# MoBA block sums of a two-layer hybrid decoder: the addition of picked blocks moved from VectorE to GpSimd

## The diff under test

A middle block is multiplied by its picks from PSUM into a new SBUF buffer `share` (float32, 4 x 65 for each of the two heads, at two places 21,664 bytes apart) by VectorE. GpSimd adds `share` into `summed`. Banks 4 and 5 are freed by the multiplication for a middle block, by `v_sum` for first and last ones. The multiplication waits until GpSimd has added the share before it; the last block's addition waits until GpSimd has added all shares of the unit; GpSimd's addition waits for the multiplication, for the first block's write and for its own addition before. `picked` becomes bfloat16 and 7 blocks wide, so that the memset for block 7 falls away (4 of 16), and the picks are announced by the comparison and the memset each.

```diff
-        picked = [sb(T0 + 12288 + i * 1024, (4, 8, 8), F32) for i in range(2)]
+        picked = [sb(T0 + 12288 + i * 448, (4, 8, 7), BF16) for i in range(2)]
+        share = sb(T0 + 13184, (4, 65), F32)
+        share_step = (34848 - 13184) // 4
...
+                mid = 0 < t[5] // 2 < 2 * t[3] + 1
+                n_part += mid
+                n_sum += not mid
+                part_no[t], sum_no[t] = n_part, n_sum
...
+        def shares():
+            return bass.AP(share.tensor, share.offset, [list(share.ap[0]), [share_step, 2], [65, 4], [1, 65]])
...
-                if t in block_no:
-                    free[4] = free[5] = ((v_sum, block_no[t]),)
+                if t in part_no:
+                    free[4] = free[5] = ((v_sum, sum_no[t]), (v_part, part_no[t]))
...
-                own = bass.AP(a.tensor, a.offset + 16 * p + b, [list(a.ap[0]), [8, 2], [64, 4], [0, 65]])
-                m = block_no[t]
+                own = bass.AP(a.tensor, a.offset + 14 * p + b, [list(a.ap[0]), [7, 2], [56, 4], [0, 65]])
+                m = part_no[t]
                 if b == 0:
-                    if m > 1:
+                    if sum_no[t] > 1:
                         dve.wait_ge(v_quot, unit_no[t])
                     e.tensor_tensor(out=summed, in0=acc(65), in1=own, op=ALU.mult).then_inc(v_sum, 1)
                 elif b < 2 * s + 1:
-                    e.tensor_tensor(out=acc(65), in0=acc(65), in1=own, op=ALU.mult).then_inc(v_part, 1)
-                    dve.wait_ge(v_part, part_no[t])
-                    dve.wait_ge(v_sum, m - 1)
-                    e.tensor_tensor(out=summed, in0=acc(65), in1=summed, op=ALU.add).then_inc(v_sum, 1)
+                    if m > 1:
+                        dve.wait_ge(g_sum, m - 1)
+                    e.tensor_tensor(out=shares(), in0=acc(65), in1=own, op=ALU.mult).then_inc(v_part, 1)
                 else:
-                    dve.wait_ge(v_sum, m - 1)
+                    dve.wait_ge(g_sum, m)
                     e.tensor_tensor(out=summed[:, :, 2:4], in0=acc(65)[:, :, 2:4], in1=summed[:, :, 2:4],
                                     op=ALU.add).then_inc(v_sum, 1)
...
                     e.tensor_scalar(out=picked[s % 2][:, tq, :, 0:nb], in0=rkv, scalar1=2.5, scalar2=None,
-                                    op0=ALU.is_lt).then_inc(v_q, 1)
-                    e.memset(picked[s % 2][:, tq, :, nb:nb + 1], 1.0).then_inc(v_pick, 1)
+                                    op0=ALU.is_lt).then_inc(v_pick, 1 if nb < 7 else 2)
+                    if nb < 7:
+                        e.memset(picked[s % 2][:, tq, :, nb:nb + 1], 1.0).then_inc(v_pick, 1)
...
+            def gather(t):
+
+                if t in part_no and 0 < t[5] // 2 < 2 * t[3] + 1:
+                    pool.wait_ge(v_part, part_no[t])
+                    pool.wait_ge(v_sum, sum_no[t])
+                    if part_no[t] > 1:
+                        pool.wait_ge(g_sum, part_no[t] - 1)
+                    e.tensor_tensor(out=summed, in0=shares(), in1=summed, op=ALU.add).then_inc(g_sum, 1)
...
+                elif kind in ('sw', 'mo'):
+                    prev.append(t)
+                elif kind == 'scores':
+                    while len(prev) > 2:
+                        gather(prev.pop(0))
+                elif kind == 'attend':
+                    while prev:
+                        gather(prev.pop(0))
```

More of the change, by code:

```diff
@@ L435, in build_program @@
                                                            sem('v_mx'), sem('v_co'), sem('v_u'), sem('v_dn'))
-        g_nsq, v_h, g_t1, g_dest = sem('g_nsq'), sem('v_h'), sem('g_t1'), sem('g_dest')
+        g_nsq, v_h, g_t1, g_dest, g_sum = sem('g_nsq'), sem('v_h'), sem('g_t1'), sem('g_dest'), sem('g_sum')
         NV, NUNIT = 16, 32
@@ L452, in build_program @@
                 first_step.setdefault(t[2], n_step - 1)
-        block_no, part_no, n_block, n_part = {}, {}, 0, 0
+        part_no, sum_no, n_part, n_sum = {}, {}, 0, 0
         for t in step_no:
             if t[0] == 'mo' and t[3] >= 2 and t[5] % 2 == 1:
[L457 to L460, removed]
+                mid = 0 < t[5] // 2 < 2 * t[3] + 1
+                n_part += mid
+                n_sum += not mid
+                part_no[t], sum_no[t] = n_part, n_sum
         unit_step, unit_at = {}, {}
@@ L943, in quotient @@
                     e.reciprocal(out=rcp[u % 2], in_=rcp[u % 2]).then_inc(v_rcp, 1)
-                elif t in block_no:
-                    dve.wait_ge(v_sum, block_no[t])
+                elif t in part_no:
+                    dve.wait_ge(v_sum, sum_no[t])
                     e.reciprocal(out=rcp[u % 2], in_=summed[:, :, :, 64]).then_inc(v_rcp, 1)
@@ L951, in quotient @@
                 rows = bass.AP(rows.tensor, rows.offset, [list(rows.ap[0]), [64, 2], [128, 4], [1, 64]])
-                top = summed[:, :, :, 0:64] if t in block_no else acc(64)
+                top = summed[:, :, :, 0:64] if t in part_no else acc(64)
                 e.tensor_tensor(out=rows, in0=top, in1=bc(rcp[u % 2], 3, 64), op=ALU.mult).then_inc(v_quot, 1)
@@ L959, in block @@
                 dve.wait_ge(p_pv, step_no[t] + 1)
-                dve.wait_ge(v_pick, 8 * l + 4 * (s - 1))
+                dve.wait_ge(v_pick, 2 * (8 * l + 4 * (s - 1)))
                 a = picked[s % 2]
-                own = bass.AP(a.tensor, a.offset + 16 * p + b, [list(a.ap[0]), [8, 2], [64, 4], [0, 65]])
-                m = block_no[t]
+                own = bass.AP(a.tensor, a.offset + 14 * p + b, [list(a.ap[0]), [7, 2], [56, 4], [0, 65]])
+                m = part_no[t]
                 if b == 0:
-                    if m > 1:
+                    if sum_no[t] > 1:
                         dve.wait_ge(v_quot, unit_no[t])
@@ L1117, in dve_program @@
                         o = prev.pop(0)
-                        if o in block_no:
+                        if o in part_no:
                             block(o)
@@ L1141, in dve_program @@
                     nb = (s * 4 + tq) // 2
-                    base = 3 * n
+                    base = 2 * n
                     gs = gsb[n % 2]
@@ L1203, in pool_program @@
             its = {}
+            prev = []
+            def gather(t):
[5 more added lines that the diff above has]
+                    e.tensor_tensor(out=summed, in0=shares(), in1=summed, op=ALU.add).then_inc(g_sum, 1)
             def wdma(dst, src, s_):
```

## The program it belongs to

```python
k_mean = jnp.mean(kb.astype(jnp.float32), axis=3)
gate = jnp.einsum('bhsd,bhnd->bhsn', qh.astype(jnp.float32), k_mean)
qblk = jnp.arange(S) // L
past = jnp.arange(nblk)[None, :] < qblk[:, None]
gate = jnp.where(past[None, None], gate, NEG_INF)
_, sel = lax.top_k(gate, topk)
...
p = jax.nn.softmax(jnp.concatenate([s_sel, s_own], axis=-1), axis=-1).astype(v.dtype)
return (jnp.einsum('bhqtl,bhqtld->bhqd', p_sel, vg)
        + jnp.einsum('bhql,bhld->bhqd', p_own, v_own))
```

## Where the time went without the edit

| | us |
|---|---|
| median of 3 runs | 2312.77 |
| lowest, highest of these | 2188.16, 2466.64 |
| the profiled execution | 2177.78 |
| its span (slowest core, first to last instruction) | 2176.1 |
| span of the fastest core in it | 2169.5 |
| busy: TensorE, VectorE, ScalarE, GpSimd | 1953.6, 1221.2, 899.1, 318.4 |

### Its profile

One profiled execution on the slowest core, in us unless ns is written; L12 is line 12 of the kernel. 1 busy time (PEld: TensorE's weight loads), 2 busy tenths in 40 slices (PEclk: granted clock), 3 DMA queues, 4 the chain that ended last, 5 costly groups with the idle time before them and its releaser, 6 DMA issues.

```text
span 2176.1 us, 36156 instructions; the slowest of 8 cores (2169.5 to 2176.1 us)
## 1 busy us (share of the span) xinstructions
PE 1953.6 (90%) x12348; PEld 898.2 (41%) x12348; DVE 1221.2 (56%) x2040; ACT 899.1 (41%) x1326; POOL 318.4 (15%) x331
## 2 busy tenths in 40 slices
PE   1687968988989999999998997898898999999999
PEld 0233433434434444444444443343343444444444
DVE  4576855666656644444465686566665664444444
ACT  2465654555644311111245576355564431111110
POOL 1345710000003000000113483000000300000000
PEclk9799979999999999999999998999999999999999
DMA  9717570101028338360612036010102810404012
GB/s 190 185 28 125 102 132 1 40 7 34 2 68 131 54 59 136 59 107 1 125 60 84 25 69 113 15 40 2 39 2 69 131 25 1 78 1 78 1 44 112
DMA packets 34016, 139.96 MB, mean 64 GB/s; under 512 B 4400, under 2 KB 4528, under 8 KB 25520
## 3 DMA queue, kind: packets, MB, share of 16 engines
q0 software_dynamic: 15408, 85.14, 24.3%
q1 hardware_dynamic: 18432, 52.52, 7.6%
HBM read 203.90 MB, written 18.87 MB: 102 GB/s over the span
## 4 chain that ended last, share of the span: by engine, by line
PE 77%; DVE 10%; issue 6%; ACT 3%; DMA 2%; POOL 1%; DVEq 0%; ACTq 0%; SPq 0%; POOLq 0%
PE PS L540 77%; DVE SB L1162 1%; ACT SB L846 1%; DMA SB<-w_ada 1%; DVE SB L1073 1%; DMA SB<-pos 1%; DVE PS L969 1%; POOL SB L1264 1%; DVE SB L989 1%; DVE SB L928 1%; DVE SB L985 1%; DVE SB L953 0%; DVEq L65 0%; DVE SB L1101 0%; PE PS L688 0%
## 5 line engine op out<-in xcount | busy, mean ns | idle before, releaser
L540 PE MATMUL PS<-SB 128*128 128x512 bf16 (+3 forms) x12092 | 1941.2, 323 | 213.2 <-ACT SB L807 39.3
L540 PEld LDWEIGHTS PS<-SB 128*128 128x128 bf16 x12092 | 884.0, 98 | 1258.8 <-issue 439.4
L846 ACT ACTIVATE SB<-PS 128x1024 bf16<-128x1024 f32 (+3 forms) x382 | 328.9, 915 | 200.2 <-PE PS L540 199.2
L859 ACT ACTIVATE SB<-PS 128x512 f32<-128x512 f32 x256 | 151.9, 596 | 592.3 <-PE PS L540 586.1
L1183 DVE SCALAR_TENSOR_TENSOR SB<-PS,SB 128x512 bf16<-128x512 f32 x256 | 176.2, 691 | 278.1 <-ACT SB L859 277.8
L1191 DVE SCALAR_TENSOR_TENSOR SB<-PS,SB 128x512 f32<-128x512 f32 x256 | 192.1, 750 | 207.7 <-PE PS L540 206.7
L1264 POOL TENSOR_TENSOR SB<-SB 128x512 bf16<-128x512 f32 x64 | 66.7, 1075 | 775.5 <-PE PS L540 680.2
L1215 POOL TENSOR_TENSOR SB<-SB 128x512 f32<-128x512 bf16 x104 | 130.8, 1262 | 160.7 <-DVE SB L921 153.8
L1162 DVE SCALAR_TENSOR_TENSOR SB<-SB,PS 128x512 f32<-128x512 f32 x128 | 87.7, 685 | 111.4 <-PE PS L540 89.5
L853 ACT ACTIVATE SB<-PS 128x512 f32<-128x512 f32 x128 | 76.4, 597 | 143.9 <-PE PS L540 143.6
L824 ACT ACTIVATE SB<-SB 128x512 bf16<-128x512 f32 x96 | 67.5, 722 | 100.4 <-DVE SB L1073 100.2
(11 more groups left out here) (72 smaller groups left out, 534.1 us busy)
## 6 DMA issues: line engine op xcount, KB each, us to landing
SB<-w_ada POOLq DMA_DIRECT2D x40, 512.0 KB, 10.5
SB<-w_in POOLq DMA_DIRECT2D x16, 1024.0 KB, 21.6
SB<-w_up POOLq DMA_DIRECT2D x16, 1024.0 KB, 17.5
SB<-w_down POOLq DMA_DIRECT2D x16, 1024.0 KB, 23.1
SB<-x SPq DMA_DIRECT2D x4, 2048.0 KB, 17.2
SB<-x SPq DMA_DIRECT2D x32, 256.0 KB, 2.8
xsp<-SB SPq DMA_DIRECT2D x4, 2048.0 KB, 8.4
SB<-xsp SPq DMA_DIRECT2D x32, 256.0 KB, 3.1
```

Source lines behind the costliest of these rows:

```text
L540: return e.matmul(o, w, r, start=start, stop=stop)
L846: e.activation(out=Pb[i % 4][:, :, q0:512], in_=bank(sc, (2, 512))[:, :, q0:512], func=AF.Exp, scale=SCALE).then_inc(a_exp, 1)
L859: e.activation(out=sqs[n % 2], in_=m_bank['up', n], func=AF.Square).then_inc(a_usq, 1)
```

## A guess before measuring

TensorE was taken as the bound, idle at most 44 us in the affected stretches; bank waits 2.4, masks 6.1 and 0.5 for cgc/cob sum to 9.0 us, less a third: 2177.8 - 6 = 2172 us, range 2160 to 2200.

## Measured

The edit hardly moved the run time (-0.33%).

The changed kernel takes 0.9967 of the time before (95% interval 0.9956 to 0.9978): 2174.85 us against 2185.02, medians of 20 runs each. In some executions of either kernel the cores of one die, or of both, run at a lower granted clock and the time is some per cent longer; the ratios in this document leave these out, so they differ from those of the medians. In us 0.9967 is 7.2 less on 2180; forecast were 6 less, and beside the forecast time of 2172 stands a profiled execution of 2175.1, with a span of 2173.6.

The account below looks back on a forecast made before the run.

Parts of the forecast that it names:

- The price of the addition: GpSimd's 80 additions of 128x520 float32: 1.29 us each, 103 us in all, upper end 2.6 us.
- B: Rival: GpSimd's additions cost up to 2.6 us, delaying the last block's addition 1.3 us at 16 unit ends; 2196 us; chance 0.11.
- The race after E: After the multiplication's end (E), VectorE's second mask starts at E+0.12, ahead of GpSimd's addition at E+0.15 at the earliest.
- Rival A: GpSimd's addition slips between the two masks, making the second chunk's values 0.45 us later at 14 places; 2181 us; chance 0.20.
- The mask term: At unit ends the masks no longer stand behind VectorE's addition: 3.05 us a layer, 6.1 us in both.
- the third taken off for ScalarE: A third of the 9.0 us sum removed, since an earlier TensorE meets ScalarE's exponentials and tanh; leaves 6 us.
- the 0.5 for `cgc` and `cob`: About 0.5 us gained from cgc and cob results that stand behind VectorE's removed addition L972.
- hidden, but just: The last block's addition, 1.85 us after the multiplication's end, would find the last GpSimd addition done at about 1.5 us.
- the bank waits: Banks 4 and 5 come free 0.87 us earlier, so TensorE's 2.4 us of waits for L972 go.
- VectorE's busy time: Over the profiled execution, VectorE busy near 1165 us, from 1221.2 before.
- C: Rival: the gain is given back in full, mask waits moving to the quotient or ScalarE; 2178 us, no change; chance 0.18.
- D: Rival: VectorE was the true bound, so a good part of its 70 us comes off; 2125 us; chance 0.01.

Follow-up runs that it names:

- e2: The change, but VectorE does the 80 additions itself, behind the masks of the next pair, GpSimd none; 0.9925 of the kernel before, 16 us faster.
- e8: The change with a second GpSimd instruction of the same size ahead of each addition; 1.0192 of the kernel before, 49 us above the change.
- e7: The change, but VectorE adds the last two middle blocks of each unit, behind the masks, GpSimd the other 48; 0.9916 of the kernel before.
- e6: The change, but VectorE adds the last middle block of each unit, behind the masks, GpSimd the other 64; 0.9943 of the kernel before.
- e1: The change, but VectorE does the 80 additions itself, right behind the multiplication and ahead of the masks; 0.9994 of the kernel before.
- e10: The kernel before, without share buffer, with only the 32 additions that have masks behind them moved behind those masks; 1.0015 of the kernel before.

## Afterwards

### Why the prediction was right, and where it wasn't

The direction, the total and the main mechanism held. Forecast -6 us, measured -7.2. Three terms of the sum were off, in part against one another, so that the total came this near owes something to luck.

- **What bounds it.** 70 us of VectorE time were worth little, and only the idle time of TensorE that ends on VectorE could be had. e2 shows it from the other side: with VectorE as busy as before the gain is more than twice as large.
- **The price of the addition:** 1.29 forecast, 1293 ns measured. B's condition didn't hold. Its mechanism is real, and its price was too low (e8: 49 us where B had 1.3 x 16 = 21, for additions dearer than e8's 2.4 us), because the wait of the multiplication was left out of the sum.
- **The race after E:** the second mask at E+0.12, as worked out, GpSimd at E+0.21. Rival A didn't occur where both exponentials were done and the masks stood directly behind the multiplication. In the other places a mask was held, which I had counted at nothing lost and nothing gained: TensorE's waits there went from 4.7 us to 5.3 in layer 0. Next to e2 and e7 it is a loss of gain: e7, which took the additions ahead of masks from GpSimd, is 6 us below e6 (2180 x 0.0027), and their intervals overlap by little. Rival A was reckoned with a second mask done at E+1.35 in the kernel before; by the earlier trace rows it is E+1.27 (444.67), which makes A a little dearer.
- **The mask term:** forecast down from 22.9 to about 15 us, measured 12.3 (6.3 + 6.0). The places were right: in layer 0 the wait fell by 0.74 to 0.88 us at each of the seven unit ends, and in the pairs ahead of them nowhere by more than 0.03. The give-back was in the right place too: waits for the exponential grew by 3.7 us (3.9 and 4.7 against 2.3 and 2.6), those at the end of attention by 1.5 (2.6 and 2.9 against 2.0 and 2.0). -10.6 - 2.4 + 3.7 + 1.5 = -7.8. Term by term: the masks, less what comes back at the quotient, gave 10.6 - 1.5 = 9.1 us where the sum had 6.1, because the mask waits fell by as much also at the four ends of a layer that it counted at nothing or at half, and of the quotient's waits only the last unit's grew; the third taken off for ScalarE was 3.0 and measured 3.7; the 0.5 for `cgc` and `cob` isn't seen (waits for L1162 were 3.5 us a layer, those for L1167 are 3.7).
- **A step that failed:** "hidden, but just" for L979 (L975 of before). It stands at E+1.65, no later than before, but it waits for GpSimd 14 times, 13.7 us in all, and taking GpSimd out of that place gave 5 us (e6). I compared it with where it stood before, and should have compared it with where it could then have stood.
- **Another:** the bank waits as a term of their own, 2.4 us. They and the mask waits are one term with two gates: e1, with the banks early and the masks as they were, measures 1.3 us, not told from nothing, and e2, with both early, 16. The sum came out because the change opens both.
- **VectorE's busy time:** forecast 1165, measured 1180.0, as instructions held by GpSimd count as busy. The addition's end was forecast at E+1.7 and is at E+1.55 at the end of the unit shown, as GpSimd lost 0.06 us to the second mask and not all of it. "L975 waiting for GpSimd by a few tenths" was 1 us on average. The multiplication waited 4 times, 3.8 us, where I had said hidden.
- **C** (all given back) is out by the interval, **D** by the size.

What stays open: how e6's 5 us are divided between the last addition's wait and the rest, and what the held masks cost the change itself. e7's further 6 us go with the masks: against e6 TensorE's waits for them fall from 11.3 to 5.3 us in both layers, while VectorE's waits for the share buffer are not shorter (9.1 against 7.2 us over the execution) and L1189 (L1173 of the change) is as busy as in e6, 47.7 us. Whether it is that they are no longer held, or that VectorE's late addition comes in their place, isn't separated: an experiment with the VectorE order of e2 and an idle GpSimd instruction beside it wasn't run.

### What to carry to other kernels

When the engine that waits needs two things, opening one gate can show nothing, as the wait moves to the other name (and an edit that opens one may close the other, as e10's did); before calling an edit worthless, try it with the other gate open. An operation that nobody waits for belongs behind those that somebody waits for, on its own engine, before it is moved to another: reordering with an early copy out of PSUM gave 16 us here, the move to GpSimd 7. If work goes to GpSimd, give it the pieces that aren't followed on VectorE by an instruction that is waited for and has two SBUF operands (e7 against e6 suggests this), and leave the last piece of a chain where it is fastest (e6).

### What the runs showed of the hardware that was not expected

GpSimd's addition of a buffer to itself took 1066 ns, that of two different buffers of the same size and type 1293 in the change (e8, and the group of L1218 above):

```profile
L1219 POOL TENSOR_TENSOR SB<-SB 128x520 f32<-128x520 f32 x80 | 85.3, 1066 | 513.2 <-DVE SB L977 513.2
```

The squares of L1264 fit to it: one operand twice, 1075 ns for 512 elements, where L1222, also float32 in and bfloat16 out but with two buffers, takes 1272. The pattern of 65-element runs at two places 21 KB apart cost GpSimd nothing that could be seen against the earlier trace rows.

A held instruction isn't held for the whole of its length. In the change, one of the held masks and the addition beside it:

```profile
485.50 1.28 POOL L1218 TENSOR_TENSOR SB<-SB 128x520 f32<-128x520 f32 x1 [2.09 <-DVE SB L976]
485.64 1.29 DVE L993 TENSOR_TENSOR SB<-SB 128x256 bf16<-128x256 bf16 x1 [0.15 <-ACT SB L851]
```

The mask ends 0.15 us after the addition, though alone it takes 0.28; so it is with all 14 held masks of the two layers. The eight held L1173 end 0.55 us after it and take 0.69 alone. Either way about 0.14 us of the instruction passes beside the other. The other way round too: at 446.90 the second mask still runs 0.19 us beside GpSimd's addition, which takes 0.06 us longer than alone.
